# Squares of nine wide norms added on VectorE before TensorE sums them, and y's two statistics in shared matmuls

### Which function is being tuned?

```python
def rmsnorm(x, g):
    xf = x.astype(jnp.float32)
    y = xf * lax.rsqrt(jnp.mean(xf * xf, axis=-1, keepdims=True) + EPS) * g.astype(jnp.float32)
    return y.astype(x.dtype)

x = x + FFN_RES * swiglu(rmsnorm(x, ffn1_norm_g[l]), ...)
h = rmsnorm(x, mix_norm_g[l])
...
y = jnp.concatenate([rmsnorm(y_attn, attn_out_norm_g[l]), rmsnorm(y_gmlp, gmlp_out_norm_g[l])], axis=-1)
x = x + (y @ w_out[l] + b_out[l])
x = x + FFN_RES * swiglu(rmsnorm(x, ffn2_norm_g[l]), ...)
return rmsnorm(x, final_norm_g)
```

### Which lines change?

For nine of the wide norms (`nf` of tiles 0, 1, 2; `n1` of 2, 3; `nm` of 1, 3; `n2` of 0, 2) a new step `ad` on VectorE adds the four squared rows to one, in two instructions, and `st` then has two matmuls in all instead of eight. `nf` of tile 3 is cut into halves, which are narrow norms and stay as they are. The steps of these norms stand one slot wider in the order, and the second `sq` waits for the first `ad`. For the 16 norms of y, four matmuls of 2 x 128 columns replace two times four of 128.

```diff
--- before.py
+++ after.py
@@ -71,6 +71,16 @@
     slots[at + 2] += [("st", key, 1), ("rs", key)]
     slots[at + 3] += [("ap", key, 0)]
     slots[at + 4] += [("ap", key, 1)]
+
+
+def added_steps(slots, key, at):
+
+    slots[at] += [("sq", key, 0)]
+    slots[at + 1] += [("ad", key, 0), ("sq", key, 1)]
+    slots[at + 2] += [("ad", key, 1)]
+    slots[at + 3] += [("st", key, 0), ("rs", key)]
+    slots[at + 4] += [("ap", key, 0)]
+    slots[at + 5] += [("ap", key, 1)]


 def mixer_slots(p, t0, t1):
@@ -89,7 +99,7 @@
                      (9, ("z", t0, 0)), (10, ("z", t0, 1)), (11, ("u", t0, 1)), (11, ("ln", t0))):
         slots[at].append(step)
     attention(slots, t0, 0)
-    norm_steps(slots, ("nm", t1), 30)
+    added_steps(slots, ("nm", t1), 29)
     for at, step in ((35, ("k", t1)), (35, ("v", t1)), (36, ("z", t1, 0)), (37, ("z", t1, 1)), (38, ("ln", t1))):
         slots[at].append(step)
     slots[38] += [("wo", t0, dm) for dm in range(4)]
@@ -97,15 +107,23 @@
     for at, step in ((39, ("q", t1, 0)), (40, ("q", t1, 1)), (41, ("u", t1, 0)), (42, ("u", t1, 1))):
         slots[at].append(step)
     attention(slots, t1, 1)
-    norm_steps(slots, ("n2", t0), 60)
+    added_steps(slots, ("n2", t0), 60)
     slots[69] += [("wo", t1, dm) for dm in range(4)]
     slots[70] += [("wo", t1, dm) for dm in range(4, 8)]
     norm_steps(slots, ("n2", t1), 71)
     return slots


+def ADDED(key):
+
+    return key[0] in ("nf", "n1") and key[1] in (0, 1, 2, 3) or key in (("nm", 1), ("nm", 3), ("n2", 0), ("n2", 2))
+
+
 def whole_norm(key):
     n = len(NORM_PARTS(key))
+    if ADDED(key):
+        return ([[("sq", key, 0)], [("ad", key, 0), ("sq", key, 1)], [("ad", key, 1)], [("st", key, 0), ("rs", key)]]
+                + [[("ap", key)]])
     return ([[("sq", key, 0)]] + [[("st", key, i), ("sq", key, i + 1)] for i in range(n - 1)]
             + [[("st", key, n - 1), ("rs", key)], [("ap", key)]])

@@ -229,6 +247,7 @@
     kT_sb = sb("kT_sb", [128, NT], BF16)
     v_sb = sb("v_sb", [128, 17, 128], BF16)
     sq_sb = sb("sq_sb", [128, 4, 512], BF16)
+    sa_sb = sb("sa_sb", [128, 2, 512], BF16)
     rs_sb = sb("rs_sb", [128, 2, 512], F32)
     silu_sb = sb("silu_sb", [128, 2, 512], BF16)
     cvec_sb = sb("cvec_sb", [128, NCV], F32)
@@ -274,7 +293,7 @@
     d_v, d_bns, d_mv = [semaphore(n) for n in ("d_v", "d_bns", "d_mv")]
     d_vn, d_pick, d_mx, d_sc = [semaphore(n) for n in ("d_vn", "d_pick", "d_mx", "d_sc")]
     d_den, d_rd, d_mk, d_g1 = [semaphore(n) for n in ("d_den", "d_rd", "d_mk", "d_g1")]
-    d_yg, d_wo, d_far, d_sq, d_sk = [semaphore(n) for n in ("d_yg", "d_wo", "d_far", "d_sq", "d_sk")]
+    d_yg, d_wo, d_far, d_sq, d_sk, d_ad, d_ah = [semaphore(n) for n in ("d_yg", "d_wo", "d_far", "d_sq", "d_sk", "d_ad", "d_ah")]

     g_pn, g_yg, g_ap = [semaphore(n) for n in ("g_pn", "g_yg", "g_ap")]

@@ -296,7 +315,7 @@


     SQ_SLOT, SQ_AFTER = {}, {}
-    ring, taken = 0, [0, 0, 0, 0]
+    ring, taken = 0, [None, None, None, None]
     for step in ORDER:
         if step[0] == "sq":
             key, part = step[1], step[2]
@@ -305,9 +324,12 @@
                 ring = 0
             slots = [0, 1, 2, 3] if wide else [ring]
             SQ_SLOT[key, part] = slots[0]
-            SQ_AFTER[key, part] = max(taken[s] for s in slots)
+            SQ_AFTER[key, part] = sorted({taken[s] for s in slots if taken[s]}, key=str)
             for s in slots:
-                taken[s] = NO["st", key, part] if key[0] != "y" else NO["st", key, 0]
+                if key[0] == "y":
+                    taken[s] = ("st", key, 0)
+                else:
+                    taken[s] = ("ad" if ADDED(key) else "st", key, part)
             ring = (slots[-1] + 1) % 4

     SQ_DONE, sq_n = {}, {a_sq: 0, d_sq: 0}
@@ -327,6 +349,7 @@
             else:
                 AP_DONE.setdefault(step[1], []).extend((d_ap, rows_d + i + 1) for i in range(len(rows)))
                 rows_d += len(rows)
+    ADDS = [step[1] for step in ORDER if step[0] == "ad"]
     RS_KEYS = [step[1] for step in ORDER if step[0] == "rs"]
     RS_NO = {key: i for i, key in enumerate(RS_KEYS)}

@@ -619,12 +642,18 @@
                 open_norm[i] = b
             pq = BANK["norm", i]
             if key[0] == "y":
+                s = SQ_SLOT[key, 0]
                 for half in range(2):
-                    s = SQ_SLOT[key, half]
                     pe.wait_ge(*SQ_DONE[key, half])
-                    for r in range(4):
-                        m = pe.h.matmul(pq[:, half * 128:half * 128 + 128], ones_sb[:, :],
-                                        sq_sb[:, s, r * 128:(r + 1) * 128], start=r == 0, stop=r == 3)
+                for r in range(4):
+                    m = pe.h.matmul(pq[:, 0:256].rearrange("p (a t) -> p a t", a=2), ones_sb[:, :],
+                                    sq_sb[:, s:s + 2, r * 128:(r + 1) * 128], start=r == 0, stop=r == 3)
+                last = True
+            elif ADDED(key):
+                n = TILE[key[1]][1]
+                for half in range(2):
+                    pe.wait_ge(d_ad, NO["ad", key, half])
+                    m = pe.h.matmul(pq[:, 0:n], ones_sb[:, :], sa_sb[:, half, 0:n], start=half == 0, stop=half == 1)
                 last = True
             else:
                 n = TILE[key[1]][1]
@@ -808,7 +837,8 @@
                 return
             rows = NORM_PARTS(key)[part]
             s = SQ_SLOT[key, part]
-            act.wait_ge(p_st, SQ_AFTER[key, part])
+            for done in SQ_AFTER[key, part]:
+                act.wait_ge(p_st if done[0] == "st" else d_ad, NO[done])
             if key[0] == "y":
                 n = key[1]
                 if part == 0:
@@ -843,7 +873,7 @@
                 act.wait_ge(p_st, NO["st", key, 0])
             else:
                 n, scale = TILE[key[1]][1], 1.0 / 1024
-                act.wait_ge(p_st, NO["st", key, len(NORM_PARTS(key)) - 1])
+                act.wait_ge(p_st, NO["st", key, 0 if ADDED(key) else len(NORM_PARTS(key)) - 1])
             if i >= 2:
                 act.wait_ge(*AP_DONE[RS_KEYS[i - 2]][7])
             out = rs_sb[:, i % 2, 0:n]
@@ -964,10 +994,21 @@
             if not SQ_BY_DVE(key, part):
                 return
             dve.wait_ge(x_in[f"{key[1]}_{part // 2}"], 32 if key[1] == "a0" else 16)
-            dve.wait_ge(p_st, SQ_AFTER[key, part])
+            for done in SQ_AFTER[key, part]:
+                dve.wait_ge(p_st, NO[done])
             for c0, c1, src in x_pieces(key[1]):
                 m = dve.h.tensor_tensor(sq_sb[:, SQ_SLOT[key, part], c0:c1], src[:, part, :], src[:, part, :], ALU.mult)
             m.then_inc(d_sq, 1)
+
+        def ad(step):
+            _, key, part = step
+            i = NO[step]
+            dve.wait_ge(*SQ_DONE[key, part])
+            dve.h.tensor_tensor(sq_sb[:, 0:2, :], sq_sb[:, 0:2, :], sq_sb[:, 2:4, :], ALU.add).then_inc(d_ah, 1)
+            if i > 2:
+                dve.wait_ge(p_st, NO["st", ADDS[i - 3], 0])
+            dve.wait_ge(d_ah, i)
+            dve.h.tensor_tensor(sa_sb[:, part, :], sq_sb[:, 0, :], sq_sb[:, 1, :], ALU.add).then_inc(d_ad, 1)

         def up(step):
             _, p, lf, t = step
@@ -1087,7 +1128,7 @@
             dve.h.scalar_tensor_tensor(x, BANK["wo", t, dm], cvec_sb[:, BO + dm:BO + dm + 1], x,
                                        ALU.add, ALU.add).then_inc(d_wo, 1)

-        do = {"sq": sq, "ap": ap, "up": up, "dn": dn, "bp": bp, "v": v, "z": z, "ln": ln, "C": shifted, "N": summed,
+        do = {"sq": sq, "ad": ad, "ap": ap, "up": up, "dn": dn, "bp": bp, "v": v, "z": z, "ln": ln, "C": shifted, "N": summed,
               "M": masked, "gm": gm, "wo": wo}
         dve.h.memset(brow_sb[:, :], 0.0).then_inc(d_con, 1)
         dve.h.memset(ones_sb[:, :], 1.0).then_inc(d_con, 1)
```

### What does the profiler show before the change?

How to read it: one execution, slowest core, us unless ns; L and a number is a source line. 1 busy time by engine, 2 the same in 40 slices (tenths; PEclk the granted TensorE clock), 3 DMA queues, 4 the chain that set the end, 5 groups by cost and what they waited for, 6 DMA issues and landing times.

```text
span 1229.1 us, 17857 instructions; the slowest of 8 cores (1219.3 to 1229.1 us)
## 1 busy us (share of the span) xinstructions
PE 1190.6 (97%) x6474; PEld 591.8 (48%) x6474; DVE 529.4 (43%) x915; ACT 428.7 (35%) x567; POOL 187.8 (15%) x216
## 2 busy tenths in 40 slices
PE   7899999999999999999999999999999999999996
PEld 4456666655534444444444444444444444444445
DVE  3422332244437753275543377542755422242145
ACT  3311011124456532457223565324573122212313
POOL 0011000000101431114300024311143000000000
PEclk9899999999999999999999999999999999999998
DMA  7478444432345346634354434467344344564444
GB/s 167 92 128 193 92 69 69 74 71 50 65 78 82 63 72 114 117 65 79 66 89 82 86 69 71 76 105 120 67 71 76 61 83 69 94 124 82 76 117 137
DMA packets 36644, 109.46 MB, mean 89 GB/s; under 512 B 4048, under 2 KB 10704, under 8 KB 36560
## 3 DMA queue, kind: packets, MB, share of 16 engines
q0 software_dynamic: 23504, 90.55, 43.7%
q1 hardware_dynamic: 11824, 17.21, 4.5%
q10 hardware_dynamic: 1232, 0.56, 0.2%
HBM read 190.45 MB, written 8.39 MB: 162 GB/s over the span
## 4 chain that ended last, share of the span: by engine, by line
PE 88%; DMA 4%; DVE 3%; ACT 2%; issue 2%; POOL 0%; ACTq 0%; DVEq 0%; SPq 0%; POOLq 0%
PE psf L584 24%; PE psf L588 24%; PE psf L608 23%; PE psm L791 4%; PE psm L702 2%; PE psm L725 2%; PE psm L636 2%; PE psm L714 2%; DVE pc_sb L1065 1%; DMA wm_sb<-win 1%; DVE x_sb L958 1%; DMA wf_sb<-wup 1%; PE ps_s L739 1%; PE psm L754 1%; PE psm L766 1%
## 5 line engine op out<-in xcount | busy, mean ns | idle before, releaser
L584 PE MATMUL psf<-h_sb,wf_sb 128*128 128x512 bf16 (+1 forms) x1488 | 328.7, 364 | 0.0
L588 PE MATMUL psf<-h_sb,wf_sb 128*128 128x512 bf16 (+1 forms) x1488 | 328.5, 364 | 0.0
L608 PE MATMUL psf<-a_sb,wf_sb 128*128 128x512 bf16 (+2 forms) x1606 | 313.4, 353 | 2.0 <-DVE x_sb L988 2.0
L979 DVE TENSOR_TENSOR a_sb<-silu_sb,psf 128x512 bf16<-128x512 bf16 (+1 forms) x198 | 127.3, 643 | 418.4 <-PE psf L588 325.1
L860 ACT ACTIVATE silu_sb<-psf 128x512 bf16<-128x512 f32 (+1 forms) x198 | 111.1, 561 | 341.5 <-PE psf L584 335.4
L608 PEld LDWEIGHTS psf<-a_sb,wf_sb 128*128 128x128 bf16 x1606 | 156.1, 98 | 147.6 <-issue 3.6
L588 PEld LDWEIGHTS psf<-h_sb,wf_sb 128*128 128x128 bf16 x1488 | 145.6, 98 | 152.5
L584 PEld LDWEIGHTS psf<-h_sb,wf_sb 128*128 128x128 bf16 x1488 | 142.7, 98 | 145.3 <-issue 3.0
L988 DVE SCALAR_TENSOR_TENSOR x_sb<-psf,x_sb 128x512 f32<-128x512 f32 (+1 forms) x152 | 91.1, 604 | 148.5 <-PE psf L608 148.2
L479 POOL DMA_DIRECT2D wf_sb<-wup x85 | 45.8, 538 | 502.7 <-PE psf L588 318.8
L860 ACT ACT_TABLE_LOAD x45 | 57.7, 1283 | 97.4 <-PE psf L584 91.1
(11 more groups left out here) (100 smaller groups left out, 813.7 us busy)
## 6 DMA issues: line engine op xcount, KB each, us to landing
wf_sb<-wup POOLq DMA_DIRECT2D x85, 512.0 KB, 5.2
wf_sb<-wdn POOLq DMA_DIRECT2D x31, 704.0 KB, 6.7
wm_sb<-win POOLq DMA_DIRECT2D x24, 512.0 KB, 6.3
wm_sb<-wout POOLq DMA_DIRECT2D x16, 512.0 KB, 5.9
outT<-x_sb SPq DMA_DIRECT2D x24, 256.0 KB, 4.9
x_sb<-xT SPq DMA_DIRECT2D x2, 2048.0 KB, 18.1
x_sb<-xT SPq DMA_DIRECT2D x8, 384.0 KB, 5.8
outT<-x_sb SPq DMA_DIRECT2D x16, 128.0 KB, 1.9
```

Of the source, the lines that this page charges most:

```text
L584: m = pe.h.matmul(pg[:, 0:n], w[:, 0, d, :], h_sb[:, d, c0:c0 + n], start=d == 0, stop=d == 7)
L588: m = pe.h.matmul(pu[:, 0:n], w[:, 1, d, :], h_sb[:, d, c0:c0 + n], start=d == 0, stop=d == 7)
L608: m = pe.h.matmul(po[:, 0:n], w[:, l, k * 128:(k + 1) * 128], a_sb[:, l, c0:c0 + n], start=l == 0, stop=l == 10)
L979: dve.h.tensor_tensor(a_sb[:, lf % 11, c0:c0 + n], silu_sb[:, g % 2, 0:n], BANK["up", g][:, 0:n], ALU.mult).then_inc(d_a, 1)
```

### How long did it take before?

| what | us |
|---|---|
| median of 3 runs | 1231.81 (1229.69 to 1460.94) |
| the profiled execution's own time | 1230.66 |
| its span on the slowest core (the others 1219.3 to 1228.8) | 1229.1 |
| TensorE matmul (PE) busy | 1190.6 (97%) |
| VectorE (DVE) busy | 529.4 (43%) |
| ScalarE (ACT) busy | 428.7 (35%) |
| GpSimd (POOL) busy | 187.8 (15%) |

### Did it help?

The edit cost 1.3% of the run time.

The change made the kernel slower. The new kernel takes 1246.66 us (median of 4 runs, 1245.47 to 1247.67), the kernel before 1231.41 us (1229.69 and up); the ratio is 1.0128 with a 95% interval of 1.0108 to 1.0148. The kernels here now and then have an execution in which one die runs slower; these are left out of every ratio and every range.

The account below looks back on a forecast made before the run. The prediction took TensorE to bound the kernel almost everywhere. Its sum was 1231.8 - 11.7 (sums of squares) - 1 (y) + 2 (new waits) + 3 (tail) = 1224 us, range 1217 to 1231.

Parts of the forecast that it names:

- 54 matmuls make 11.7 us: Sums of squares of nine norms: six of eight matmuls go in each, at 0.22 us apiece, gaining 11.7 us.
- y gives 0 to 2 us, take 1: Sums for y: same columns, half the matmuls, 9.8 us busy with overlapping ends; gain 0 to 2 us, 1 taken.
- A pair of adds is 2.1 us, 37 us in all: VectorE gains 18 pairs of adds, 1024 and 512 elements, estimated from 1.37 us per bf16 tensor_tensor of 1024.
- A slot of some 4 us between the parts and four banks ahead, so 2 us of new waits: Mixer: the slot between the new step's parts and TensorE's four PSUM banks ahead limit new waits to 2 us.
- The tail loses some 3 us: Tail: second add ends about 1204.4, where TensorE's second sum was over by about 1201.7; end some 3 us later.
- strongest way to no gain: Mixer: VectorE queues behind ScalarE's squares, evictions slip, TensorE waits about 1 us at most of 18 adds; 1235 us.

### Why was the prediction wrong?

The forecast was a gain of 7 us to 1224 us; the kernel became slower, 1246.66 against 1231.41 us. **The main cause:** at four of the nine norms, those inside the mixer, the new adds stand on VectorE behind attention's mask step of 4.6 to 5.6 us, and add, square, add then run one behind the other while TensorE, which takes its steps strictly in order, already stands at the sum. It waits 0.72 and 3.01 us at each, and its granted clock then falls to the lower level, half of full speed. With those four norms alone put back the kernel took 1227.36 us, 19.3 us less. With the waits left and only filled with idle matmuls, so that the clock stayed up, it took 1237.58 us: about 9 of the 19 us are the clock. The other 10 are near what the waits for the adds (14.9 us) leave when the 24 matmuls saved at those norms (5.2 us) are taken off. That sum does not close exactly: TensorE's waits for the mask step grew too, from 1.9 to 4.4 us in all.

- *"54 matmuls make 11.7 us."* Right where nothing waits: the two `nf` norms woven into plain matmul groups came out 1.3 us ahead each, which is 6 x 0.22, and the two `n1` norms 1.2 to 1.8 us each in the six traces with the adds.
- *"y gives 0 to 2 us, take 1."* Its sums are busy 9.6 us instead of 9.8, and with the four mixer norms put back the stretches that hold all of y's norms took 0.6 us less together: nothing is won that can be told from chance. The columns are the same.
- *"A pair of adds is 2.1 us, 37 us in all."* It is 0.684 + 0.425 = 1.11 us, 20 in all. The price came from the mean of the mask multiply, 1.37 us, and that mean is of two kinds. In the trace before, the one that the forecast was read from, its 32 instructions have a minimum of 0.684 us, a median of 0.687 and a maximum of 2.861. In both kernels 20 of them overlap no multiply of GpSimd's and take 0.68 to 0.69 us; the other 12 run beside GpSimd's scaling of y and take 1.85 to 2.86. No run took GpSimd's work away, so that it is the reason is not shown by an experiment. The size was wrong to the safe side; what the mean hid was worse, a step that holds VectorE for about 5 us exactly where the new adds were queued. The Trainium skill, "SBUF — State Buffer", section "Who interferes with whom", says that a VectorE instruction with two SBUF inputs contends with a GpSimd instruction that reads SBUF and that issue order decides which of the two blocks. The trace agrees as far as 2.84 against 0.685 us for one instruction goes; but the multiply is the one that is stretched although it is recorded as starting first, at 428.24 against GpSimd's 428.62 us. The Trainium skill, "VectorE: DVE Perf Modes", section "The perf-mode tier table", gives a bf16 tensor_tensor in SBUF twice the fp32 rate, 1224 ns for 2048 elements; by that an estimate of 0.6 to 0.7 us for 1024 would have been nearer than 1.37, and the trace has 0.684.
- *"A slot of some 4 us between the parts and four banks ahead, so 2 us of new waits."* **This is the step that failed.** A slot is a place in an order, not a time. At `nm` of tile 1 the first squares were ready at 428.0 us, but VectorE stood in the mask step until 433.8, so the slots between the parts had passed before the chain began. The four banks did not help either, since the sum itself stands in TensorE's order ahead of the next group: from 424.99 us TensorE ran three groups, at 432.2 half of attention's product, and stood. Four norms lost 14.9 us in waits for the adds alone, against 2 us forecast. When the second squares got rows of their own, the second wait fell from 3.01 to 1.35 us, and the kernel took 1235.77 us. When the sums of `n2` were put two matmul groups later, still behind the same mask step and the same chain, their waits went away, and their two stretches went from 3.0 and 3.4 us behind to 1.0 us ahead. For `nm`, two other places only exchanged the wait for another of about 3 us, and the kernels with these moves took 1230 to 1235 us. That the mask step is what holds the first add is read from the trace and was not tested by itself: where `nm`'s chain stood clear of it, y's squares, which share the chain's tile, came late instead.
- *The clock* was not in the sum. The mean grant of the cores was 0.992 to 0.995 before and 0.981 to 0.988 after; with the waits filled it was back at 0.991 to 0.995. The Trainium skill, "TensorE: Matmul & The Clock Gate", section "HAM oscillation — how this bites in real kernels", says, of a kernel that waits for DMA, that waits between bursts of matmuls throttle the engine and that the next burst starts cold; here the waits are for VectorE, and the run with the waits filled agrees, by 9.1 us.
- *"The tail loses some 3 us."* Right in kind and high in size: the change and the five kernels made from it all have this tail, and the stretch from the last 512-wide groups to the last eviction is 0.6 to 3.1 us longer in them than before, 1.8 in the mean. TensorE's new wait there is 1.37 us; the forecast had put the adds at twice their price.
- *The forecast's strongest way to no gain*, evictions that slip and about 1 us lost at most of the 18 adds (1235 us), had the engine right and the shape wrong: the sums of four norms wait for nothing, that of one, in the tail, waits 1.4 us, and those of the other four almost 4 us each.

### What carries over to other kernels?

Before work is moved from the bound engine to a half-idle one, look at what that engine does in the very stretch where the new step is queued, by minimum, median and maximum of its instructions and not by the mean or by the share of a 70 us window. If the moved work makes a chain that goes to and fro between engines through one buffer, ask where the bound engine will stand when the chain ends, leave it work of its own ahead of the step that needs the result, and give the halves separate buffers. A wait of the bound engine can cost more than its length: here 14.9 us of TensorE's waits cost another 9.1 us, because the matmuls behind them ran slow.

### What did the runs show that was not expected?

64 matmuls without use made the kernel 9.1 us faster (1246.66 to 1237.58 us): with them the granted clock no longer fell at any of the four waits. And the same VectorE multiply of 1024 bf16 elements takes 0.685 us alone and up to 2.845 us beside GpSimd's, so that two of them hold VectorE for 5.6 us.
